# Products of z and v with features on partitions, and transposing DMAs behind them

### What does this kernel compute?

```python
def fox_mixer(h, w_in, b_f, w_out):           # layer 0: 16 heads of 128 features
    q, k, v, z, f = jnp.split(h @ w_in, ...)
    ...                                       # causal softmax attention with forget gates
        outs.append(jnp.einsum('bhqk,bkhd->bqhd', p.astype(v.dtype), v[:, :kl]))
    return (o * jax.nn.silu(z)) @ w_out

def diff_mixer(h, w_in, lam_q, lam_k, subln_g, w_out, rel_bias, layer_idx):
    q, k, v, z = jnp.split(h @ w_in, ...)     # layer 1: 8 heads, two q/k maps of 128, v of 256 features
    ...
        a = p[:, :, 0] - lam * p[:, :, 1]
        outs.append(jnp.einsum('bhqk,bkhe->bqhe', a.astype(v.dtype), v[:, :kl]))
    o = o * lax.rsqrt(jnp.mean(o * o, axis=-1, keepdims=True) + RMS_EPS) * subln_g
    return (o * (1.0 - lambda_init) * jax.nn.silu(z)) @ w_out
```

### What was edited?

For heads 1 to 13 of layer 0 and 0 to 6 of layer 1, the units of v and z become `staged`: they are computed as those of q and k are, features on partitions, 512 positions a matmul. VectorE, ScalarE or GpSimd write a result of 128x512 bf16 into a part of a temporary that has been read (of the unit itself, or of the one before), and after TURN_LAG of the scheduler's time a transposing DMA on SyncE's queue puts it in its place. Writers of the temporaries wait for that DMA. The gain of layer 1's z becomes a column for each half of the features (`gcol`). v of the staged heads of layer 0 moves to the free ends of A and B, 144 columns a block instead of 129, and three loads of the layer's end wait for its last readers.

```diff
+            def turn():
+                if ("turn", k) in last:
+                    tprev[N, k] = last["turn", k]
+                W.dma(sp, "tt%d" % k, "turn", N, k)
+                last["turn", k] = ("turn", N, k)
+                placed(U, k, st, m)
+
+            def out():
+                if U.staged:
+                    sc.after(TURN_LAG, turn)          # TURN_LAG = 1000
+                else:
+                    placed(U, k, st, m)
...
+                self.staged = 0 < u < NH - 2
+                self.v = mem("BA"[u % 2], 57344, 4608) if self.staged else mem("M", b + 8192, 4128)
...
 def wino(u, i, p):
-            U = Unit(0, u, i, p, i == 0, False)
+            staged = i == 1 and fox[u].staged
+            U = Unit(0, u, i, p, i == 0 or staged, False, staged)
...
 def unit(u, kind, p):
-            U = Unit(1, u, kind, p, kind < 2, u == 0 and p == 0 and kind < 3)
+            staged = kind > 1 and u < ND - 1
+            U = Unit(1, u, kind, p, kind < 2 or staged, u == 0 and p == 0 and kind < 3, staged)
...
 Flow.start
                     b = self.blocks[0]
+                    if not all(own.get(("v", p, 0)) == b.u for p in range(b.i // 8 + 1)):
+                        return
...
-        ucost = lambda k: 56 * mm_ns(512) if k < 2 else 224 * mm_ns(128)
+        ucost = lambda k, u: 56 * mm_ns(512) if k < 2 or u < ND - 1 else 224 * mm_ns(128)
...
+        def stage(U, k):
+            P = units[U.N - 1]
+            v = {2: P.U, 5: U.U, 4: P.T, 3: U.T}[k]
+            return mem(v.buf, v.off + (1024 if k in (2, 4) else 0), 1024).ap
+        def put_left(U, k):
+            if not U.staged:
+                return place_left(U, k)
+            if k in (2, 4):
+                return sum_left(U.N - 1, {2: 5, 4: 3}[k])
+            return [("put", U.N, 4)] if k == 3 and U.seed and U.kind != 3 else []
+        def sum_turned(N, k):
+            return [key for key in (("turn", N, {"T": 3, "U": 5}[k]), ("turn", N + 1, {"T": 4, "U": 2}[k])) if key in T]
...
 tadd of product 7
                         on.wait_ge(("prod", N, 7), ("tadd", N, 6))
+                        if N > 1:
+                            on.wait_ge(*sum_turned(N - 2, "U"))
...
 GpSimd, zgain
+                    if U.staged:
+                        on.wait_ge(("zmul", N, k), ("gcol",), *put_left(U, k))
+                        e.tensor_tensor(out=stage(U, k), in0=temps[1].H[g % 2].ap, in1=gcol[:, m:m + 1].to_broadcast([128, 512]),
+                                        op=ALU.mult).then_inc(sems["zgain"], 1)
+                        continue
...
 SyncE
+                elif kind == "turn":
+                    N, k = a
+                    U = units[N]
+                    on.wait_ge(("put", N, k) if ("put", N, k) in T else ("zgain", N, k) if U.li else ("zmul", N, k))
+                    if (N, k) in tprev:
+                        on.wait_ge(tprev[N, k])
+                    on.wait_ge(*place_left(U, k))
+                    e.dma_start_transpose(out=place(U, k), in_=stage(U, k)).then_inc(sems["tt%d" % k], 16)
```

More of the change, by code:

```diff
@@ L35 @@
 PV_LAG = 10000
+TURN_LAG = 1000
 PROD = {1: (0, 0), 2: (1, 2), 3: (6, 3), 4: (3, 6), 5: (4, 4), 6: (5, 5), 7: (2, 1)}
@@ L53 @@
     "gate_bias": "vsetup", "gate_totc": "vsetup", "gate_cum": "vsetup", "gate_c": "vsetup", "bsel": "vsetup", "lam_mul": "vsetup",
-    "lam_sum": "vsetup", "lam_sub": "vsetup", "lam_add": "vsetup", "gain": "vsetup", "nb31": "vsetup", "e_tril": "vsetup",
+    "lam_sum": "vsetup", "lam_sub": "vsetup", "lam_add": "vsetup", "gain": "vsetup", "gcol": "vsetup", "nb31": "vsetup", "e_tril": "vsetup",
     "ln_sum": "lnstat", "ln_mean": "lnstat", "ln_sq": "lnstat", "ln_var": "lnstat", "center": "centred", "scale": "scaled",
@@ L191, with __init__ @@
 class Unit:
-    def __init__(self, li, u, kind, p, fm, seed):
-        self.li, self.u, self.kind, self.p, self.fm, self.seed = li, u, kind, p, fm, seed
+    def __init__(self, li, u, kind, p, fm, seed, staged=False):
+        self.li, self.u, self.kind, self.p, self.fm, self.seed, self.staged = li, u, kind, p, fm, seed, staged
 class Slot:
@@ L220, in build_program @@
     subln_g = din("subln_g", [1, 256])
+    subln_c = din("subln_c", [128, 2])
     bias_t = din("bias_t", [ND, 128, 256])
@@ L289, in build_program @@
         neglam = misc.ap[:, 5:6]
+        gcol = misc.ap[:, 8:10]
         ln_row = [[mem("M", oX, 8192, F32), mem("M", oX + 8192, 8192, F32)],
@@ L309, in __init__ @@
                 self.k = mem("M", b + 4096, 4096)
-                self.v = mem("M", b + 8192, 4128)
+                self.staged = 0 < u < NH - 2
+                self.v = mem("BA"[u % 2], 57344, 4608) if self.staged else mem("M", b + 8192, 4128)
                 self.z = mem("M", b + 12320, 4096)
@@ L365, in build_program @@
         gprev = {}
+        tprev = {}
         gdone = {}
@@ L514, in result @@
                 leave(b, "put", N, k)
-                placed(U, k, st, m)
+                out()
                 return
@@ L548, in placed @@
                     for blk in range(4 * st, 4 * st + 4):
-                        T["fv" if m else "fz", u, blk] = T["put", U.N, k] if m else T["zmul", U.N, k]
+                        T["fv" if m else "fz", u, blk] = T["turn", U.N, k] if U.staged else T["put", U.N, k] if m else T["zmul", U.N, k]
                 return
@@ L552, in placed @@
             for blk in range(4 * st, 4 * st + 4):
-                T[K, u, m, blk] = T["zgain", U.N, k] if K == "z" else T["put", U.N, k]
+                T[K, u, m, blk] = T["turn", U.N, k] if U.staged else T["zgain", U.N, k] if K == "z" else T["put", U.N, k]
             U.left -= 1
@@ L807, in diff_setup @@
         def diff_setup():
-            for k in range(4):
+            for k in range(5):
                 W.dma(sp, "dset%d" % k, "dset", k)
@@ L818, in diff_setup3 @@
         def diff_setup3():
-            for kind in ("lam_sub", "lam_add", "gain", "nb31"):
+            for kind in ("lam_sub", "lam_add", "gain", "gcol", "nb31"):
                 W.add(dve, kind)
@@ L1117, in build_program @@
         s1 = sum_x(0, 1)
-        W.add(pool, "ones", 1)
+        for u in (1, 2, NH - 1):
+            W.add(pool, "ones", u)
         for u in range(1, NH):
@@ L1195, in build_program @@
             starts[n] = pos
-            pos += ucost(k)
+            pos += ucost(k, u)
         end = pos
@@ L1404, in tensor_program @@
                         k = i0 + n - 2 * I
-                        ins = e.matmul(pb[b][:, k * 129:(k + 1) * 129], lhsT=pt.ap[:, n * 128:(n + 1) * 128], rhs=F.v3[:, j, :],
+                        ins = e.matmul(pb[b][:, k * 129:(k + 1) * 129], lhsT=pt.ap[:, n * 128:(n + 1) * 128], rhs=F.v3[:, j, 0:129],
                                        start=(j == 0 and n == 0), stop=(j == 2 * I + k), skip_group_check=True)
@@ L1480, in tensor_program, with put_at, sum_left @@
                     raise ValueError(kind)
+        def stage(U, k):
+            P = units[U.N - 1]
+            v = {2: P.U, 5: U.U, 4: P.T, 3: U.T}[k]
+            return mem(v.buf, v.off + (1024 if k in (2, 4) else 0), 1024).ap
+        def put_at(U, k):
+            return stage(U, k) if U.staged else place(U, k)
+        def put_left(U, k):
[4 more added lines that the diff above has]
+            return [("put", U.N, 4)] if k == 3 and U.seed and U.kind != 3 else []
+        def sum_left(N, k):
+            return [("put", N, k) if ("put", N, k) in T else ("zadd", N, k)]
+        def sum_turned(N, k):
+            return [key for key in (("turn", N, {"T": 3, "U": 5}[k]), ("turn", N + 1, {"T": 4, "U": 2}[k])) if key in T]
         def place(U, k):
@@ L1499, in place_left @@
                     return [plain_end] + ([("ones", 1)] if U.kind else [])
+                if m and U.kind and u in (2, NH - 1):
+                    return [("ones", u), ("pv0", u - 2)]
                 if U.kind == 0:
@@ L1537, in scalar_program @@
                         if N > 1:
-                            on.wait_ge(("put", N - 2, 5) if ("put", N - 2, 5) in T else ("zadd", N - 2, 5))
+                            on.wait_ge(("put", N - 2, 5) if ("put", N - 2, 5) in T else ("zadd", N - 2, 5), *sum_turned(N - 2, "U"))
                         on.wait_ge(("outp", 0, 15, 3), ("xo", 0, 14, 0), ("xo", 0, 14, 1), ("scale", 0, 14, 3))
@@ L1544, in scalar_program @@
                             p3 = 4 if units[N - 3].seed else 3
-                            on.wait_ge(("put", N - 3, p3) if ("put", N - 3, p3) in T else ("zadd", N - 3, p3))
+                            on.wait_ge(("put", N - 3, p3) if ("put", N - 3, p3) in T else ("zadd", N - 3, p3), *sum_turned(N - 3, "T"))
                     e.activation(out=(U.U if k == 7 else U.T).ap, in_=pb[prods[N, k][0]][:, :], func=AF.Copy).then_inc(sems["copied"], 1)
@@ L1549, in scalar_program @@
                     U = units[N]
-                    on.wait_ge(("prod", N, k), *place_left(U, k))
-                    d, src = place(U, k), pb[prods[N, k][0]][:, :]
```

(27 more changed lines are left out.)

### Where does the old version spend its time?

How to read it: one execution, slowest core, us unless ns; L and a number is a source line. 1 busy time by engine, 2 the same in 40 slices (tenths; PEclk the granted TensorE clock), 3 DMA queues, 4 the chain that set the end, 5 groups by cost and what they waited for, 6 DMA issues and landing times.

```text
span 2671.1 us, 70133 instructions; the slowest of 8 cores (2660.5 to 2671.1 us)
## 1 busy us (share of the span) xinstructions
PE 2565.6 (96%) x25152; PEld 1777.7 (67%) x25152; DVE 1511.9 (57%) x3583; ACT 1264.2 (47%) x3273; POOL 389.7 (15%) x715
## 2 busy tenths in 40 slices
PE   7899999999999999899999999999999999989998
PEld 4577777777777777454466666767676757585443
DVE  2544444444444444466647576767576667665766
ACT  0465555555555556353325444444454545456221
POOL 2000000000000000000103232323232324222100
PEclk9999999999999999999999999999999999999999
DMA  9232222222222227898634545545445554557552
GB/s 152 49 66 51 50 49 49 49 51 49 49 50 50 49 52 132 239 233 235 156 55 74 82 76 85 81 81 83 83 76 91 75 91 76 90 110 201 196 191 79
DMA packets 328963, 256.27 MB, mean 96 GB/s; under 512 B 237104, under 2 KB 269744, under 8 KB 323760
## 3 DMA queue, kind: packets, MB, share of 16 engines
q1 hardware_dynamic: 281840, 157.24, 24.2%
q0 software_dynamic: 46784, 94.55, 23.4%
HBM read 239.81 MB, written 49.15 MB: 108 GB/s over the span
## 4 chain that ended last, share of the span: by engine, by line
PE 88%; issue 3%; DVE 3%; ACT 3%; DMA 2%; POOL 1%; DVEq 0%; another core or an unknown queue 0%; ACTq 0%; POOLq 0%; SPq 0%
PE pb L1372 27%; PE pb L1369 26%; PE pb L1432 16%; PE pb L1405 5%; PE pb L1391 4%; PE pb L1470 4%; PE pb L1449 3%; ACT M L1628 1%; PE pb L1442 1%; PE pb L1341 1%; PE pb L1339 1%; DMA A<-xs 1%; DVE M L1726 1%; DMA B<-M 0%; DMA M<-x 0%
## 5 line engine op out<-in xcount | busy, mean ns | idle before, releaser
L1583 ACT ACTIVATE M<-pb,M 128x256 bf16<-128x256 f32 (+1 forms) x1152 | 520.3, 462 | 385.9 <-PE pb L1391 351.4
L1369 PE MATMUL pb<-B,M 128*128 128x512 bf16 x1848 | 501.2, 384 | 7.3 <-DVE M L1805 4.7
L1372 PE MATMUL pb<-M,B 128*128 128x128 bf16 x7392 | 503.5, 219 | 2.3 <-DVE M L1846 2.0
L1372 PEld LDWEIGHTS pb<-M,B 128*128 128x128 bf16 x7392 | 446.1, 98 | 14.4 <-issue 2.9
L1372 PE MATMUL pb<-M,A 128*128 128x128 bf16 x6304 | 441.0, 219 | 4.4 <-DVE M L1717 1.9
L1369 PE MATMUL pb<-A,M 128*128 128x512 bf16 x1576 | 422.0, 379 | 8.0 <-DVE M L1726 8.0
L1372 PEld LDWEIGHTS pb<-M,A 128*128 128x128 bf16 x6304 | 383.4, 98 | 18.5 <-issue 5.3
L1717 DVE TENSOR_TENSOR M<-pb,M 128x512 bf16<-128x512 f32 x244 | 168.2, 690 | 274.0 <-PE pb L1369 212.4
L1405 PE MATMUL pb<-M 128*128 128x129 bf16 x2176 | 311.5, 220 | 4.6 <-DVE M L1774 3.7
L1391 PE MATMUL pb<-M 128*128 128x256 bf16 (+1 forms) x1152 | 306.9, 267 | 2.0 <-ACT M L1583 1.3
L1628 ACT ACTIVATE M<-pb 128x512 bf16<-128x512 f32 (+3 forms) x512 | 263.2, 529 | 40.9 <-PE pb L1449 36.4
(11 more groups left out here) (148 smaller groups left out, 2866.6 us busy)
## 6 DMA issues: line engine op xcount, KB each, us to landing
M<-w1s POOLq DMA_DIRECT2D x128, 256.0 KB, 4.9
M<-w0s POOLq DMA_DIRECT2D x30, 1024.0 KB, 10.3
M<-x SPq DMA_DIRECT2D x15, 1024.0 KB, 6.1
x1d<-M SPq DMA_DIRECT2D x30, 512.0 KB, 4.0
gtd<-M SPq DMA_DIRECT2D x238, 64.0 KB, 1.8
M<-x1d SPq DMA_DIRECT2D x10, 1024.0 KB, 7.1
y<-M SPq DMA_DIRECT2D x20, 512.0 KB, 5.8
B<-w1o POOLq DMA_DIRECT2D x4, 2048.0 KB, 30.9
```

What stands on the lines that cost most here:

```text
L1369: ins = e.matmul(pb[b][:, :], lhsT=Wk.ap[:, kc * 128:kc * 128 + 128], rhs=X.ap[:, kc * 512:kc * 512 + 512], start=(first and kc == 0), sto ...
L1372: ins = e.matmul(pb[b][:, kk * 128:(kk + 1) * 128], lhsT=X.ap[:, kc * 512 + kk * 128:kc * 512 + kk * 128 + 128], rhs=Wk.ap[:, kc * 128:kc ...
L1583: e.activation(out=Pt[t % NP].ap[:, 0:w], in_=pb[s][:, 0:w], func=AF.Exp, bias=bsel[u % 2].ap[:, j * 8 + I:j * 8 + I + 1], scale=SCALE).th ...
```

### How long did it take before?

| | before |
|---|---|
| time, median of 3 runs | 2674.42 us (2671.13 to 2734.99) |
| profiled execution: its time, span of the slowest core | 2672.68 us, 2671.1 us |
| spans of the 8 cores | 2660.5 to 2671.1 us |
| granted TensorE clock, mean of each core | 0.989 to 0.993 |
| TensorE busy | 2565.6 us (96%), 25152 matmuls |
| VectorE, ScalarE, GpSimd busy | 1511.9 us (57%), 1264.2 us (47%), 389.7 us (15%) |
| chain that ended last, by engine | PE 88%, issue 3%, DVE 3%, ACT 3%, DMA 2%, POOL 1% |
| transposing DMAs of SyncE within the main buffer | 350, median 3.4 us from issue to landing |
| one w0s load (1024 KB), one w1s load (256 KB) | median 10.3 us and 4.9 us |

### What happened to the run time?

New time over old: 1.0077, so slower.

| | before | after |
|---|---|---|
| time, median | 2673.14 us (2671.13 to 2734.99, 4 runs) | 2694.02 us (2692.72 to 2762.09, 4 runs) |
| ratio to before | | 1.0077, 95% interval 1.0061 to 1.0093 |
| profiled execution: time, span of the slowest core | 2672.68, 2671.1 us | 2694.12, 2692.6 us |
| TensorE busy, matmuls | 2565.6 us, 25152 | 2553.8 us, 16080 |
| granted TensorE clock, mean of each core | 0.989 to 0.993 | 0.985 to 0.989 |

The kernel is 21 us slower, by 0.8%, where a gain of about 17 us was forecast. The matmuls fell by 9072, as worked out.

The account below looks back on a forecast made before the run. The prediction took TensorE to bound both changed stages. 54 staged units at 0.41 us save 22 us, all on the path, less some 4 us given back to queue waits: 2656 us, range 2641 to 2675.

Parts of the forecast that it names:

- the queue waits for VectorE mostly because it has nothing else to do: SyncE's in-order queue: its waits behind maps, up to 10.1 us, were taken as mostly idleness, so few would reach TensorE.
- some 4 us given back: Both layers, mostly layer 1: the loss expected from the few SyncE queue waits that reach TensorE, some 4 us.
- the 22 us saved: Layers 0 and 1: 54 staged units, each saving 0.41 us of TensorE time, 22 us in all.
- The DMA engines have room, being busy for 0.27 and 0.50: Layers 0 and 1: the 216 added transposing DMAs of 128 KB were claimed to fit, at these busy shares.
- The price of a matmul: Both layers on TensorE: 55.8 ns for 128 columns, 216.0 ns for 512; 0.41 us saved for each unit.
- That all of it lies on the path: Both layers: the whole 22 us saved on TensorE was claimed to shorten the kernel's time.
- Layer 0: Layer 0, bound by TensorE: 13 x 2 staged units, each claimed to save 0.41 us.
- The temporaries: Staged units' temporaries: claimed to come round only after six to nine products of 1.7 us, so few waits reach TensorE.
- The rival: Layer 1: turns stuck behind maps make 28 units give back 76 us, about 2728 us; slower by over 2%: chance 0.08.

### Why was the prediction wrong?

A turn is here the transposing DMA that puts a result of a staged unit in its place; a map is a block's weights of attention, which another transposing DMA turns for the product with v; both stand in SyncE's queue.

- **The main cause.** The loss lies in layer 1 and comes from waits of TensorE for transposing DMAs, 30.8 us in ten places where before there was none, and from the low clock behind them. In five heads, TensorE waited 2.5 to 5.3 us at the first product of maps and v, for the last of the four turns of v. Two things held that turn back, and both were shown: it stood in SyncE's queue behind the transposing DMA of a map that VectorE had still to write, and four weight loads of 256 KB filled the DMA engines at that time. Queuing v's turns at once, with the instructions of all other engines in the same order, took the kernel from 2694.0 to 2677.4 us; halving those loads alone, 2675.1 us; both together, 2667.7 us, with no such wait left in the slowest core's trace and 135.3 us a head instead of 142.1.
- **The step that failed** is "the queue waits for VectorE mostly because it has nothing else to do", and with it "I expect few of these waits to reach TensorE: some 4 us given back". In all 43 us were given back, the 22 us saved and 21 us more, and not 4. With turns in the queue, a wait for VectorE holds back work that is ready. In one head v's last result was put at 1801.2, the map was ready at 1805.0, its DMA was issued by 1809.7, and only then came the turn, which landed at 1812.3. "The DMA engines have room, being busy for 0.27 and 0.50" failed with it, since those are averages: in the 12 us that mattered the share was 1.17 to 1.27.
- **The price of a matmul** was right: 55.8 ns for 128 columns and 216.0 ns for 512, so 0.41 us saved for a unit. Over five heads of layer 1 that is 4 x 5 x 0.41 = 8.2 us, and TensorE's busy time fell by 9 us, from 657.3 us to the 648.1 us of the kernel with the waits for turns taken away (at a clock of 0.99 and of 1.00, so a part of the 9 us is the clock's). The Trainium skill ("TensorE: Matmul & The Clock Gate", section "Wait — 56ns, not 53.3ns?") puts a fixed cost of about 2.5 ns on each matmul at the full clock, and these traces agree: 128 and 512 columns at 2.4 GHz are 53.3 and 213.3 ns, and 2.5 and 2.7 ns less than measured.
- **That all of it lies on the path** was not right. Five heads lasted 5 x 136.5 = 682.5 us before and 676.5 to 682.0 us on the eight cores with the waits for turns taken away, 3 us less at the median of 679.7, where 8.2 us less was forecast; the slowest core, at 676.5, came nearest to the 674.3 forecast by luck. A part went to a wait that the sum had at nothing: TensorE's wait for ScalarE at the products of q and k grew from 10.0 to 15.8 us in these heads, while the largest wait for VectorE fell from 8.8 to 5.9 us.
- **Layer 0** gave most of its share. Forecast were 26 x 0.41 = 10.7 us; the change in layer 0 alone took 2664.4 us against 2671.2, 7 us. On the slowest core 3.2 us went to waits for turns of v, but cores without such a wait also reached the end of the layer only 8 us earlier. What holds back the rest stays open.
- **The temporaries** were rightly not the trouble: waits of VectorE's sums for turns came to 2.1 us in layer 1, on 2 occasions.
- **The rival** that the prediction named for the other side was a turn stuck behind a map, once for each of 28 staged units and by 2.7 us, for 2728 us. The mechanism was that one. But it struck once for each of five heads, on v's second unit alone, by 2.5 to 5.3 us, and a loss under 2% was left outside the range.
- **The clock** was left out of the sum. After an idle 4.07 us the granted clock was 0.68 for the next 4 us and 0.90 for the 4 after that. Over five heads of the slowest core TensorE was busy 662.6 us for matmuls that took 648.1 us with the waits away: 14.5 us beside 19.7 us of idle time. By the medians of six cores it is 8 us beside 18 us.
- **Head 6.** A second loss was not forecast at all. Behind the last staged head TensorE waited four times for the transposing DMAs of maps, 9.9 us. With v's turns at once, the heads 0 to 5 alone staged took 2666.6 us against 2677.4 with head 6 too, though four units' gain of 1.6 us was given up. Halving the weight loads, head 7's among them, left these waits (10.8 us), so it is not the loads. The order in which the scheduler lays head 6's attention beside the last units changed with the staging; which of its terms does it (the gate on v, or the units' assumed cost) was not tried.
- **That the turns transpose** is not the main cause. As plain copies of the same bytes in the same places the kernel took 2686.9 us, 7 us less, with 33.4 us of waits for DMAs, and the map's DMA beside them still took 4.2 us to issue.
- **What is left of the change.** The two remedies that keep the output, turns at once and head 6 unstaged, give 2666.6 us together, where the kernel before took 2671.6 us. The change in layer 0 alone gives 2664.4 us: even so mended, the staging of layer 1 is not shown to gain anything.

### What carries over to other kernels?

A queue in order that idles on waits is not a queue with room. Before work is added to it, read what stands ahead of each new item at the moment when it is ready, and what the DMA engines do in those few microseconds; a share over the stage hides both. Queue an item that the critical engine will want ahead of any item whose input is not ready yet. And count a wait of TensorE of a few microseconds for more than its length: here slow matmuls behind the waits added 0.4 to 0.7 us to each microsecond of idle time.

### What did the runs show of the hardware?

- Issuing a transposing DMA of 128x512 bf16 holds SyncE 1.19 us when little is under way, and one of a map of 128x2048 took 3.17 to 5.96 us behind three turns and four weight loads (five heads), and 1.32 to 1.97 us in three heads with those loads halved and v's turns ahead of it. The time to issue grows with what is under way, so the backlog of the engines comes back into the queue that issues. A turn took 2.4 us from issue to landing at best, and in that stretch, queued at once, 8.3 us.
- Weight loads issued by GpSimd slow a turn issued by SyncE. The Trainium skill ("DMA: Bandwidth & Descriptors", section "Issuing engines are not separate DMA queues") says that DMAs of all issuing engines run on the same 16 DMA engines and interleave. The runs agree: halving GpSimd's loads alone shortened the waits for SyncE's turns from 2.5 to 5.3 us to 1.65 to 2.14 us.
- 216 turns of 128 KB raised the DMA share of layer 0 from 0.27 to 0.39 and that of layer 1's steady heads from 0.52 to 0.59.
